# A residual load on another DMA queue, and two top-8 rounds moved from one token tile to the next, in a two-layer fp32 mixture-of-experts kernel

### What does this kernel compute?

```python
# D_MODEL 1024, SEQ 512, CTX_LEN 256, 8 heads, 16 experts, capacity 64 tokens each, D_EXPERT 1024, all float32
def ec_moe(h, w_router, w_gate, w_up, w_down):
    b, n, d = h.shape
    cap = EC_CAPACITY * n // N_EXPERTS
    logits = jnp.einsum('bnd,de->ben', h, w_router, preferred_element_type=jnp.float32)
    aff = jax.nn.softmax(logits, axis=1)
    g, idx = lax.top_k(aff, cap)
    xs = jax.vmap(lambda hb, ib: hb[ib])(h, idx)
    a = jnp.einsum('becd,edf->becf', xs, w_gate)
    u = jnp.einsum('becd,edf->becf', xs, w_up)
    y = jnp.einsum('becf,efd->becd', jax.nn.silu(a) * u, w_down) * g[..., None].astype(h.dtype)
    return jax.vmap(lambda yb, ib: jnp.zeros((n, d), yb.dtype).at[ib.reshape(-1)].add(yb.reshape(-1, d)))(y, idx)

for i in range(DEPTH):                      # DEPTH 2
    ...
    if i % N_MIXERS == 0:                   # layer 0: latent attention
        ...
        x = x + g_m * (ox @ mla_w_out[m])
    else:                                   # layer 1: short convolution
        x = x + g_m * short_conv_mixer(hx, conv_w_in[m], conv_w[m], conv_w_out[m])
    x = x + g_f * ec_moe(modulate(x, norm_ffn[i], sh_f, sc_f), router_w[i], exp_w_gate[i], exp_w_up[i], exp_w_down[i])
```

### Which lines change?

Two things are changed. The load of `x` into `acc` in layer 0 is issued by ACT, on its own queue, and no longer by SP ahead of weight chunks 4 and 5; it still waits for `pv_done`. And the eight rounds over the first 256 tokens, in both layers, are placed otherwise: rounds 0 to 2 instead of 0 to 4 stand in tile 2, and rounds 3 to 7 instead of 5 to 7 in tile 3, of them three instead of one ahead of the second add of that tile. The number of rounds is the same.

```diff
@@ block.sync
             sp.wait_ge(pv_done, HEADS)
-            sp.dma_start(acc, x[0].rearrange("(t p) d -> p t d", p=P)).then_inc(xres_in, 16)
             load_chunk(0, 4)
             load_chunk(0, 5)
             sp.wait_ge(mo_done[0], 2 * XT)
@@ block.scalar
+            act.wait_ge(pv_done, HEADS)
+            act.dma_start(acc, x[0].rearrange("(t p) d -> p t d", p=P)).then_inc(xres_in, 16)
             router_part(0)
             experts(0)
@@ block.vector, router_part
                         gates(t - 1)
                         if t == XT - 1:
-                            best(0, 5, 6)
+                            best(0, 3, 4)
                         weigh(t - 1)
                         if t == XT - 1:
-                            best(0, 6, 7)
+                            best(0, 4, 5)
                         take_gates(t - 1)
-                    if t == XT - 2:
-                        best(0, 0, 1)
                     if t == XT - 1:
-                        best(0, 7, 8)
+                        best(0, 5, 8)
                         rev = slice(CAP - 1, None, -1)
@@
                     add_mix(t, 1)
                     if t == XT - 2:
-                        best(0, 1, 3)
+                        best(0, 0, 1)
                     take_xT(t)
                     root(t)
                     if t == XT - 2:
-                        best(0, 3, 5)
+                        best(0, 1, 3)
```

### What does the profiler show before the change?

How to read it: one execution, slowest core, us unless ns; L and a number is a source line. 1 busy time by engine, 2 the same in 40 slices (tenths; PEclk the granted TensorE clock), 3 DMA queues, 4 the chain that set the end, 5 groups by cost and what they waited for, 6 DMA issues and landing times.

```text
span 1685.6 us, 15093 instructions
## 1 busy us (share of the span) xinstructions
PE 1514.7 (90%) x6382; PEld 637.1 (38%) x6382; DVE 542.5 (32%) x980; ACT 230.0 (14%) x423; POOL 67.6 (4%) x58
## 2 busy tenths in 40 slices
PE   4988898989959999998899899999499999988897
PEld 2544554545423333333233344444233333333232
DVE  1245444453371232323223421112613223222222
ACT  3123333232320000000000200003200000000000
POOL 0000000000010000000000040000000000000000
PEclk9998989999989999999999999999799999999999
DMA  9335242439258999999999950303589999999997
GB/s 375 126 150 199 85 165 100 150 107 411 105 199 364 427 426 426 426 427 428 426 427 428 405 207 10 140 27 147 185 341 427 426 427 426 427 428 426 427 427 301
DMA packets 56059, 504.88 MB, mean 300 GB/s; under 512 B 7631, under 2 KB 7854, under 8 KB 25018
## 3 DMA queue, kind: packets, MB, share of 16 engines
q1 hardware_dynamic: 51744, 490.68, 70.6%
q0 software_dynamic: 2752, 8.92, 1.5%
q10 hardware_dynamic: 1498, 4.33, 0.6%
HBM read 497.62 MB, written 6.29 MB: 299 GB/s over the span
## 4 chain that ended last, share of the span: by engine, by line
PE 63%; DMA 26%; DVE 7%; ACT 2%; issue 2%; ACTq 0%; DVEq 0%; POOLq 0%
PE ps L733 24%; DMA ring<-in_exp_w_up_dram 12%; PE ps L814 10%; DMA ring<-in_exp_w_gate_dram 10%; PE ps L628 7%; PE ps L747 3%; PE ps L568 3%; PE ps L596 3%; PE ps L471 3%; DMA work<-in_exp_w_up_dram 2%; PE ps L530 2%; PE ps L398 2%; PE ps L572 1%; DMA work<-in_ada_w_dram 1%; PE ps L584 1%
## 5 line engine op out<-in xcount | busy, mean ns | idle before, releaser
L733 PE MATMUL ps<-ring,work 128*64 128x512 f32 x2016 | 452.7, 598 | 38.2 <-DMA ring<-in_exp_w_gate_dram 16.0
L733 PEld LDWEIGHTS ps<-ring,work 128*64 128x64 f32 x2016 | 140.7, 137 | 330.9 <-issue 277.8
L733 PE MATMUL ps<-work 128*64 128x512 f32 x1056 | 239.1, 601 | 23.3 <-DMA work<-in_exp_w_gate_dram 9.4
L1376 DVE TENSOR_TENSOR work<-ps,work 128x1024 f32<-128x1024 f32 x120 | 141.3, 1219 | 289.0 <-PE ps L747 289.0
L733 PEld LDWEIGHTS ps<-work 128*64 128x64 f32 x1056 | 74.0, 138 | 177.2 <-issue 146.5
L747 PE MATMUL ps<-work 64*128 64x512 f32 x480 | 119.2, 615 | 0.0
L995 ACT ACTIVATE work<-ps 128x512 f32<-128x512 f32 x32 | 19.1, 597 | 511.3 <-PE ps L733 511.3
L1394 DVE SCALAR_TENSOR_TENSOR work<-ps,gate_e,gate_ffn 128x512 f32<-128x512 f32 x32 | 24.0, 752 | 185.8 <-PE ps L733 185.8
L1387 DVE TENSOR_TENSOR work<-work,ps 128x512 f32<-128x512 f32 x32 | 22.0, 687 | 188.6 <-issue 156.3
L814 PE MATMUL ps<-ring 128*128 128x512 f32 x192 | 82.6, 592 | 0.0
L814 PE MATMUL ps<-ring,work 128*128 128x512 f32 x192 | 82.6, 592 | 0.0
(11 more groups left out here) (238 smaller groups left out, 1195.7 us busy)
## 6 DMA issues: line engine op xcount, KB each, us to landing
ring<-in_exp_w_up_dram SPq DMA_DIRECT2D x42, 2048.0 KB, 34.5
ring<-in_exp_w_down_dram SPq DMA_DIRECT2D x42, 2048.0 KB, 37.5
ring<-in_exp_w_gate_dram SPq DMA_DIRECT2D x42, 2048.0 KB, 32.5
ring<-in_ada_w_dram SPq DMA_DIRECT2D x22, 2048.0 KB, 7.5
work<-in_exp_w_gate_dram SPq DMA_DIRECT2D x22, 2048.0 KB, 36.0
work<-in_exp_w_up_dram SPq DMA_DIRECT2D x22, 2048.0 KB, 33.7
work<-in_exp_w_down_dram SPq DMA_DIRECT2D x22, 2048.0 KB, 33.6
ring<-in_conv_w_in_dram SPq DMA_DIRECT2D x3, 2048.0 KB
```

What stands on the lines that cost most here:

```text
L733: last = mm(PS[64 * h:64 * h + 64, bank, :], lhsT[:, m * P + 64 * j:m * P + 64 * j + 64], slot_rows[sl][:, m, h * BANK:(h + 1) * BANK], st ...
L1376: v.tensor_tensor(row, PS[:, b:b + 2, :], row, ALU.add).then_inc(added[L], 1)
```

### What were the times without the change?

| | us |
|---|---|
| median of 3 runs | 1687.09 |
| lowest, highest | 1685.67, 1688.1 |
| the profiled execution's own time | 1688.1 |
| span of its profile | 1685.6 |
| PE busy | 1514.7 (90%) |
| DVE busy | 542.5 (32%) |
| chain that ended last, by engine | PE 63%, DMA 26%, DVE 7%, ACT 2% |

### What did the forecast say?

The prediction took the PE-then-DVE chain between attention and experts as the bound, the weight stream standing still until the first expert releases a slot. Sum: 1687.1 + 5.4 (load) + 5.0 (rounds) = 1697.5 us, range 1691.5 to 1699.5 us.

### Faster or slower?

Slower: a run takes 0.93% more time than it did.

| | before | after |
|---|---|---|
| median, us | 1686.44 (4 runs) | 1702.55 (4 runs) |
| lowest, highest, us | 1685.67, 1688.1 | 1700.61, 1703.68 |
| span of the profile, us | 1685.6 | 1701.3 |
| PE busy, us | 1514.7 | 1520.9 |
| DVE busy, us | 542.5 | 542.3 |

The kernel is slower by 16.1 us: ratio 1.0093, 95% interval 1.0076 to 1.011. That is more than the 10.4 us forecast, and 1702.55 us lies outside the stated range.

The account below looks back on a forecast made before the run.

Parts of the forecast that it names:

- both delays: Between attention and experts: PE 5.4 us late once for `x`, and the moved rounds 5.0 us for both layers.
- the load land late because it shares the engines with the chunks: Layer 0, load of `x` on ACT's queue: lands last, at about 429 to 430 us instead of 421.5 us.
- The forecast of 5.4 us for PE's wait: Layer 0, transposes needing `x`: with a 0.7 us add, PE waits until about 430.6 us instead of 425.14 us, once.
- The forecast of 2.5 us in each layer for the two rounds: Before the last half tile's add: two 1.47 us rounds less 0.41 us spare on DVE; 5.0 us for both layers.
- a late start of the experts moves the end by as much: Expert stages: the weight stream starts from the first expert's slot release, so a late start delays the end equally.
- the filled slots: Strongest case for not slower: load lands by 425 us, full slots take up the experts' later start; 1687.5 us, held unlikely.

### Why the prediction had the direction and both delays right, and the size wrong

The change had two parts. The load of the residual `x` in layer 0 (2 MB) went from the queue of SP, where it stood ahead of two 2 MB weight chunks, to ACT's queue beside them. And two of the rounds in which DVE finds the best tokens went from the third token tile to the fourth, ahead of that tile's last add. The forecast was 1697.5 us, 10.4 us more; the kernel took 1702.55 us, 16.1 us more. The main cause of the measured outcome is the load, which now shares the DMA engines with the two chunks and lands 18.3 us after its issue instead of 9.0 us: moved alone it cost 10.6 us (1696.88 us against 1686.33 us); the rounds moved alone cost 5.4 us (1691.77 us).

**The forecast had the load land late because it shares the engines with the chunks: right.** It took 18.3 us instead of 9.0 us. With the load on ACT's queue and the two chunks held back until it had landed, it took 8.8 us and the kernel's time did not differ from before (ratio 0.9997, 0.9988 to 1.0007). From 418 to 422 us both queues moved 96 packets, but 1.31 MB for the chunks and 0.39 MB for the load: the engines alternate by packets, and the load's are short. "DMA: Bandwidth & Descriptors" of the Trainium skill, section "Queues, rings and completion order", says that each engine goes round robin between the queues it has work for, packet by packet; the equal counts agree with it. The same page, under "Issuing engines are not separate DMA queues", says that transfers from different engines run on the same 16 DMA engines and interleave. The trace agrees: in those 4 us SP's queue used 76.8% of the engines' time and ACT's 23.9%.

**The forecast of 5.4 us for PE's wait: too small by 1.1 us.** PE came to the transposes that need `x` 6.5 us later than before, by the start of the same instruction in both traces. The forecast had the load land last of the transfers, at 429.9 us, 17.4 us after its issue. It did land last, but 18.3 us after its issue, and PE started 0.9 us behind the landing, where the forecast had 0.7 us. The traffic does not stop at once: the rate was 401 GB/s from 427 to 428 us, then 115 GB/s, then 12 GB/s from 429 to 430 us, with the end of the load in this tail. The kernel before has such a tail too, with 492 GB/s from 428 to 429 us and 33 and 16 GB/s in the two microseconds behind it.

**What the wait does to PE's clock: this step was missing, and it is the largest single error, 2.9 us.** The forecast counted a pause of PE as its length and put the work behind it at its old speed. But behind the pause of 6.4 us the granted clock was 0.50 (1.2 GHz) from 432 to 436 us, and the six matmuls there took 5.21 us instead of 2.74 us, the transposes ahead of them 1.13 us instead of 0.63 us. With the load alone moved and seven extra matmul calls that filled the wait, the same six took 2.74 us at a clock of 1.00, though `x` was as late, and the kernel was 7.5 us over the one before and no longer 10.6 us. "TensorE: Matmul & The Clock Gate" of the Trainium skill, Part 1, states that the throttled clock is the default and that activity releases it; the rows agree, with 0.50 behind the pause and 0.94 in the next four microseconds. The trace of the kernel before already held a sign of this price. Ahead of layer 0's experts PE waits 4.71 us, and the four transposes behind it, of the same form, take 1.13 us at a clock of 0.50:

```profile
501.54 1.13 PE L723 MATMUL ps<-ident,work 128*128 128x128 f32 x4 [4.71 <-DMA work<-xn_rows,row_no]
```

```profile
500.00:504.00 4.00, 1.13 (x4) 0.73 (x4) 1.19 (x2) 0.00 (x0) 2.48 (x4) 0.50 0.61 183
```

**The forecast of 2.5 us in each layer for the two rounds: right, with a small remainder left out.** DVE's add had 0.41 us to spare and two rounds of 1.47 us were put ahead of it. In both layers PE reached the last half tile's transposes 2.6 us later for it. One round moved raised PE's wait by 1.10 us, which shows that the spare time is counted once. Behind the longer wait the transposes and small products ran at a lower clock: 0.8 us more in layer 0 and 0.4 us in layer 1. With the rounds alone moved it was 0.4 us in each layer, with a clock of 0.62 from 480 to 484 us against 0.76 before. Counted from layer 0's first output product, that kernel was 5.9 us late at layer 1's row numbers and 4.9 us at the end by its trace, and 5.4 us by the medians, where 5.0 us had been forecast; so the closeness of 5.4 to 5.0 us is in part luck.

**The forecast that a late start of the experts moves the end by as much: right to about 1 us.** The first weight chunk that needs a released slot was issued 12.07 us later, layer 1 began 12.31 us later, and of a total of 15.7 us between the two profiles nothing was taken up by the filled slots. An error ahead of the experts is therefore an error of the result. In two other kernels, counted from layer 0's first output product, an expert stage gave back about 1 us: layer 1's with the rounds alone moved (5.9 us late, then 4.9 us), and layer 0's with the load moved and 13 extra matmul calls in the wait (11.2 us late, then 10.1 us). Why is not shown.

The sum by the traces, from the first output product on: 6.5 us wait for `x`, 2.9 us at the low clock behind it, 2.6 + 2.6 us for the rounds, 0.8 + 0.4 us for the transposes and small products at the lower clock behind them, and 0.9 us of small differences from the row numbers to the ends of the two expert stages (0.30 + 0.24 + 0.37 us), together 16.8 us, from which the 1.1 us by which this execution was ahead at that point comes off: 15.7 us, the difference of the two profiles' spans (1701.3 and 1685.6 us). The 0.9 us were not tested one by one; part of it lies in the first expert's matmuls, 13.42 us instead of 13.04 us for the first 48 in layer 0.

### What carries over to other kernels?

Here a short, urgent load did better ahead of bulk loads on their own queue than beside them on another: both queues moved the same number of packets, so the load with its 4.1 KB packets, beside packets of 13.7 KB, got 23% of the bytes. Before an urgent load moves to another queue, compare the packet sizes of what it will meet there. When a change makes PE wait for several microseconds, price the matmuls behind the wait as well: look in the trace for an earlier pause of that kind (here one of 4.71 us) and at the granted clock behind it. Filler work between the waits of a chain is free only up to the idle time in front of the next link, here 0.41 us.

### What did the runs show of the hardware that was not expected?

- A pause of 6.4 us cost PE another 2.9 us behind it; the granted clock was 0.50 from 432 to 436 us and back at 0.94 on average from 436 to 440 us. With the load alone moved the clock stood at 0.50 from 426 us on, and with the whole change only from 430 us on, yet the six matmuls behind the pause took much the same, 5.12 and 5.21 us.
- One fp32 matmul call of 128x512 is two passes of about 0.44 us each: 13 calls made 26 entries and took 11.32 us.
- Equal packet counts on two queues (96 and 96 in 4 us) meant 1.31 MB against 0.39 MB.
